# Block two: the latent rows as jobs between the steps of stick breaking

**Profiler page.** One profiled execution on the slowest core, in us unless ns is written; L12 is line 12 of the kernel. 1 busy time (PEld: TensorE's weight loads), 2 busy tenths in 40 slices (PEclk: granted clock), 3 DMA queues, 4 the chain that ended last, 5 costly groups with the idle time before them and its releaser, 6 DMA issues. The chain is left out here.

```text
span 4743.1 us, 105248 instructions
## 1 busy us (share of the span) xinstructions
PE 4102.1 (86%) x43986; PEld 3151.5 (66%) x43986; DVE 2756.3 (58%) x4726; ACT 1549.2 (33%) x2721; POOL 1498.3 (32%) x1210
## 2 busy tenths in 40 slices
PE   6999888869989799888886999599679889978898
PEld 4878688836657587678874667488436677853566
DVE  3465455556657357545556665755657656557565
ACT  1333232325542133222224552200356420025542
POOL 2233143411004323324432013655132145514213
PEclk8999999979999899899998999699899999989899
DMA  6455533261235545643324134433312443340324
GB/s 195 154 176 190 167 83 83 60 219 33 62 93 173 156 152 202 201 118 83 83 79 123 46 78 168 149 111 104 122 35 66 126 163 100 104 142 7 83 64 175
DMA packets 502686, 560.45 MB, mean 118 GB/s; under 512 B 97532, under 2 KB 397084, under 8 KB 500180
## 3 DMA queue, kind: packets, MB, share of 16 engines
q1 hardware_dynamic: 374676, 475.93, 32.2%
q10 hardware_dynamic: 127616, 78.95, 5.7%
HBM read 366.75 MB, written 192.23 MB: 118 GB/s over the span
## 5 line engine op out<-in xcount | busy, mean ns | idle before, releaser
L1096 PE MATMUL pr_acc<-hH,pr_wh 128*128 128x512 f32 (+1 forms) x1288 | 482.4, 375 | 0.0
L1097 PE MATMUL pr_acc<-hL,pr_wh 128*128 128x512 f32 (+1 forms) x1288 | 466.1, 362 | 0.0
L1098 PE MATMUL pr_acc<-hH,pr_wl 128*128 128x512 f32 (+1 forms) x1288 | 465.6, 361 | 0.0
L2660 ACT ACTIVATE an_p<-an_p,an_stat 128x1280 f32<-128x1280 f32 (+5 forms) x372 | 339.7, 914 | 162.0 <-DVE an_stat L2738 156.5
L2600 PE MATMUL an_t<-ident,an_p 128*128 128x128 f32 x2152 | 318.5, 282 | 40.5 <-ACT an_pT L2667 28.1
L2600 PEld LDWEIGHTS an_t<-ident,an_p 128*128 128x128 f32 x2152 | 235.8, 141 | 164.1 <-issue 68.0
L2693 POOL TENSOR_TENSOR an_kl<-an_k,an_kh 128x1280 fp32r<-128x1280 f32 (+3 forms) x36 | 78.5, 2181 | 833.6 <-DVE an_qh L2718 833.6
L2734 DVE CUSTOM_DVE_ANT_0 an_p<-an_s,an_mask 128x256 f32<-128x256 f32 (+8 forms) x308 | 274.8, 892 | 99.5 <-PE an_s L2583 67.1
L2091 POOL TENSOR_TENSOR rk_ml<-rk_g,rk_lmask 128x256 f32<-128x256 f32 x300 | 210.7, 729 | 357.7 <-PE rk_ps L1812 357.0
L1465 POOL TENSOR_TENSOR sp_sl<-sp_w,sp_sh 128x512 fp32r<-128x512 f32 x172 | 246.0, 1437 | 196.4 <-DVE sp_sh L1540 177.9
L2625 PE MATMUL an_oacc<-an_pT,an_v 128*64 128x512 f32 (+3 forms) x1224 | 297.9, 561 | 4.0 <-DVE an_pT L2745 1.9
(11 more groups left out here) (386 smaller groups left out, 10011.3 us busy)
## 6 DMA issues: line engine op xcount, KB each, us to landing
CHK<-ri_out SPq DMA_DIRECT2D x24, 1920.0 KB, 8.0
rk_in<-CHK SPq DMA_DIRECT2D x120, 384.0 KB, 6.5
pr_w<-in_w_in ACTq DMA_DIRECT2D x58, 512.0 KB, 3.9
UT<-pr_out SPq DMA_DIRECT2D x45, 640.0 KB, 4.3
sp_w<-in_w_in ACTq DMA_DIRECT2D x50, 512.0 KB, 5.1
U<-sp_c SPq DMA_DIRECT2D x100, 256.0 KB, 2.0
mod_w<-in_w_mod SPq DMA_DIRECT2D x16, 1024.0 KB, 7.9
mo_w<-in_w_out SPq DMA_DIRECT2D x16, 1024.0 KB, 10.2
```

The costliest lines, as they stand in the source:

```text
L1096: nc.tensor.matmul(out, wh[:, u, k, 0:m], hi, start=(k == 0), stop=False)
L1097: nc.tensor.matmul(out, wh[:, u, k, 0:m], lo, start=False, stop=False)
L1098: ins = nc.tensor.matmul(out, wl[:, u, k, 0:m], hi, start=False, stop=(k == KT - 1))
L2660: nc.scalar.activation(row, row, ACT.Exp, bias=stat[:, n % NPM, j, 1:2], scale=heads[groups[n][0]].scale, accum_out=total[:, n % 4, j:j + ...
```

**Starting point.**

| | us |
|---|---|
| median of 3 runs (lowest, highest) | 4755.05 (4751.96, 4761.22) |
| the profiled execution | 4744.87 |
| its span in the trace | 4743.1 |
| TensorE busy | 4102.1 (86%) |
| VectorE busy | 2756.3 (58%) |
| ScalarE busy | 1549.2 (33%) |
| GpSimd busy | 1498.3 (32%) |

**Computes.**

```python
proj = jnp.einsum('bsd,dc->bsc', h_res, w_in[l])
(fq, fk, fv, f_logit, sq, sk, sv, c_q, c_kv, k_rot, mq, gate) = jnp.split(proj, offsets, axis=-1)
log_f = jax.nn.log_sigmoid((f_logit + b_forget[l]).astype(jnp.float32))
f_cum = jnp.cumsum(log_f, axis=1).transpose(0, 2, 1)
...
q_mla = jnp.einsum('bsr,rc->bsc', _rms_norm_2(c_q, mla_q_norm_g[l]), w_mla_q_up[l])
q_full = jnp.concatenate([q_mla[..., :MLA_NOPE], _rope(q_mla[..., MLA_NOPE:], positions)], axis=-1)
kv_mla = jnp.einsum('bsr,rc->bsc', _rms_norm_2(c_kv, mla_kv_norm_g[l]), w_mla_kv_up[l])
k_rope = jnp.broadcast_to(_rope(k_rot, positions)[:, :, None, :], (b, s, N_MLA_HEADS, MLA_ROPE))
...
# stick breaking, for a block of 128 queries
valid = key_pos[None, :] < q_pos[:, None]
z = jnp.einsum('bhqd,bhkd->bhqk', qb, k).astype(jnp.float32) * scale
log_keep = jnp.where(valid, jax.nn.log_sigmoid(-z), 0.0)
log_tail = lax.cumsum(log_keep, axis=3, reverse=True) - log_keep
w = jnp.where(valid, jnp.exp(jax.nn.log_sigmoid(z) + log_tail), 0.0)
return jnp.einsum('bhqk,bhkd->bhqd', w.astype(v.dtype), v)
```

**Modification.**

`latent_rows` is gone. A class `LatentRows` holds its work, cut into jobs of 512 columns, as one program for each engine. Each program is divided by slot numbers: slot 2·st and slot 2·st + 1 belong to step st of stick breaking, and `side.upto(n)` runs the program up to slot n at that place in the engine's own order. The matrix products all go through the turning bank `T`, which has one job at a time: 2 of the rotated key rows, 2 + 2 of variances, 6 products for queries, 6 permutations and 8 products for keys and values. Their results go through a ring of 6 buffers. The lower parts of the split are now made by GpSimd, and the results of stick breaking are stored from 2 buffers instead of 4.

```diff
+class LatentRows:
...
+    NHF, QD, NQT, NKT, R4, RING = 4, 96, 3, 4, 32, 6
+    BANK = {6: ("rot", 0), 7: ("rot", 1), 8: ("var", 0), 10: ("var", 1), 13: ("kvar", 0), 14: ("kvar", 1),
+            16: ("q", 0, 0), 17: ("q", 1, 0), 18: ("perm", 0, 0), 19: ("q", 2, 0), 20: ("perm", 1, 0), 21: ("q", 0, 1),
+            22: ("perm", 2, 0), 23: ("q", 1, 1), 24: ("perm", 0, 1), 25: ("q", 2, 1), 26: ("perm", 1, 1), 28: ("perm", 2, 1),
+            30: ("k", 0, 0), 31: ("k", 0, 1), 32: ("k", 1, 0), 33: ("k", 1, 1), 34: ("k", 2, 0), 36: ("k", 2, 1),
+            37: ("k", 3, 0), 38: ("k", 3, 1)}
...
+    def written(self, eng, job):
+
+        eng.wait_ge(self.tt.sem, self.tt.nth(self.no[job] + 1))
+
+    def emptied(self, eng, job):
+
+        eng.wait_ge(self.tf.sem, self.tf.nth(self.no[job] + 1))
...
+        for slot, job in sorted(self.BANK.items()):
+            if job[0] in ("q", "k"):
+                yield slot
+                n = self.copies.index(job)
+                r = n % self.RING
+                self.written(act, job)
+                if n >= self.RING:
+                    act.wait_ge(self.piece[r].sem, self.piece[r].after(self.stores(r, n)))
+                nc.scalar.copy(self.ob[:, r, :], self.T[:]).then_inc(self.tf.sem, 1)
...
+    def tensor(self, pe):
+        nc, T = self.core.nc, self.T
+        for slot, job in sorted(self.BANK.items()):
+            yield slot
+            kind = job[0]
+            pe.wait_ge(self.tf.sem, self.tf.nth(self.no[job]))
+            c = job[-1]
...
+                pe.wait_ge(self.const.sem, self.const.nth(1))
+                pe.wait_ge(self.sq.sem, self.sq.nth(c + 1))
+                for k in range(2):
+                    ins = nc.tensor.matmul(T[:], self.ones[:], self.sqb[:, k, :], start=(k == 0), stop=(k == 1))
+            elif kind == "kvar":
+                pe.wait_ge(self.sq.sem, self.sq.nth(3))
+                ins = nc.tensor.matmul(T[:], self.ones[:], self.sqb[:, c, :], start=True, stop=True)
+            elif kind == "perm":
+                self.emptied(pe, ("q", job[1], c))
+                r = self.copies.index(("q", job[1], c)) % self.RING
+                ins = nc.tensor.matmul(T[:], self.pm[:], self.ob[:, r, :], start=True, stop=True)
+            else:
+                i = job[1]
+                w = slice(i * P, (i + 1) * P)
+                parts = [(self.wqH[:, k, w], self.wqL[:, k, w], k) for k in range(2)] if kind == "q" else [(self.wkH[:, w], self.wkL[:, w], 0)]
+                pe.wait_ge(self.w_lo.sem, self.w_lo.nth(2))
+                pe.wait_ge(self.lo.sem, self.lo.nth(2 * c + 2 if kind == "q" else 5 + c))
+                for j, (wh, wl, k) in enumerate(parts):
+                    nc.tensor.matmul(T[:], wh, self.xH[:, k, cols], start=(j == 0), stop=False)
+                    nc.tensor.matmul(T[:], wh, self.xL[:, k, cols], start=False, stop=False)
+                    ins = nc.tensor.matmul(T[:], wl, self.xH[:, k, cols], start=False, stop=(j == len(parts) - 1))
+            ins.then_inc(self.tt.sem, 1)
...
+        def lower(n, k, c):
+            pool.wait_ge(self.hi.sem, self.hi.nth(n + 1))
+            cols = self.half[c]
+            nc.gpsimd.tensor_tensor(self.xL[:, k, cols], self.x[:, k, cols], self.xH[:, k, cols], ALU.subtract).then_inc(self.lo.sem, 1)
+        for c in range(2):
+            yield 11 + c
+            for k in range(2):
+                lower(2 * c + k, k, c)
+        for c in range(2):
+            yield 27 + c
+            lower(4 + c, 0, c)
...
+        def rotate(job, rows, to):
+            self.written(dve, job)
+            c = job[-1]
+            n = self.turn_number(job)
+            for row in rows:
+                ins = V.tensor_tensor(tm[row:row + R4, c, :], T[row:row + R4, :], tc[row:row + R4, 1, self.half[c]], ALU.mult)
+            ins.then_inc(self.tf.sem, 1)
+            for row in rows:
+                ins = V.tensor_tensor(to[row:row + R4], to[row:row + R4], tc[row:row + R4, 0, self.half[c]], ALU.mult)
+            ins.then_inc(self.turned.sem, 1)
+            dve.wait_ge(self.turned.sem, self.turned.nth(n + 1))
+            for row in rows:
+                ins = V.tensor_tensor(to[row:row + R4], to[row:row + R4], tm[row:row + R4, c, :], ALU.add)
+            ins.then_inc(self.done.sem, 1)
+
+        def variance(job, k):
+            self.written(dve, job)
+            V.tensor_scalar(rs[:, self.half[job[1]]], T[:], 1.0 / (k * P), RMS_EPS, ALU.mult, ALU.add).then_inc(self.tf.sem, 1)
+
+        def normed(n, k, c, gain):
+            cols = self.half[c]
+            V.scalar_tensor_tensor(self.x[:, k, cols], self.x[:, k, cols], self.g[:, gain:gain + 1], rs[:, cols], ALU.mult, ALU.mult) \
+                .then_inc(self.xn.sem, 1)
+
+        def upper(n, k, c):
+            cols = self.half[c]
+            dve.wait_ge(self.xn.sem, self.xn.nth(n + 1))
+            V.tensor_copy(self.xH[:, k, cols], self.x[:, k, cols]).then_inc(self.hi.sem, 1)
...
+        for slot, job in sorted(self.BANK.items()):
+            if job[0] == "perm":
+                yield slot
+                r = self.copies.index(("q", job[1], job[2])) % self.RING
+                rotate(job, self.rope_rows(job[1]), self.ob[:, r, :])
+            if slot == 20:
+                yield slot
+                dve.wait_ge(self.rr.sem, self.rr.nth(3))
+                for c in range(2):
+                    normed(4 + c, 0, c, 2)
+            if slot == 26:
+                yield slot
+                self.written(dve, ("q", 2, 1))
+                for c in range(2):
+                    upper(4 + c, 0, c)
...
-    turns = [x for st in sorted(turning) for x in turning[st]]
+    turns = []
+    for st in range(NS + 1):
+        turns += turning.get(st, []) + [LatentRows.BANK[n] for n in (2 * st, 2 * st + 1) if n in LatentRows.BANK]
     turn_no = {x: n for n, x in enumerate(turns)}
...
-        ost = core.sb(s, "sb_o", [P, NE, HQ, P])
+        ost = core.sb(s, "sb_o", [P, 2, HQ, P])
...
+        rows = LatentRows(core, l, s, T, tt, tf)
+        rows.no = turn_no
...
+                side = Slots(rows.sync(sp_))
                 for e in range(NE):
+                    side.upto(2 * min(last_step[e] + 2, NS) - 1)
                     sp_.wait_ge(tf.sem, tf.nth(turn_no["f", e] + 1))
-                    sp_.dma_start(dst(e // NC, e % NC), ost[:, e, :, :]).then_inc(stored.sem, 16)
-                sp_.wait_ge(stored.sem, stored.after(NE))
+                    sp_.dma_start(dst(e // NC, e % NC), ost[:, e % 2, :, :]).then_inc(stored[e % 2].sem, 16)
+                side.rest()
+                for u in range(2):
+                    sp_.wait_ge(stored[u].sem, stored[u].after(NE // 2))
+                rows.landed(sp_)
...
+                side = Slots(rows.tensor(pe))
...
                 for st in range(NS):
                     for x in turning.get(st, []):
                         turn(*x)
+                    side.upto(2 * st)
                     for a in range(2):
                         sums(st, a)
                     if st + 2 < NS:
                         scores(st + 2)
+                    side.upto(2 * st + 1)
                     if st:
                         weigh(st - 1)
+                side.rest()
                 weigh(NS - 1)
...
-                        to = ost[:, x, :, :]
+                        to = ost[:, x % 2, :, :]
+                        if x >= 2:
+                            act.wait_ge(stored[x % 2].sem, stored[x % 2].after(x // 2))
                     nc.scalar.copy(to.rearrange("p b c -> p (b c)"), T[:]).then_inc(tf.sem, 1)
+                side = Slots(rows.scalar(act))
...
                     for a in range(2):
                         if st + 1 < NS:
                             log(st + 1, a)
+                        side.upto(2 * st)
                         weights(st, a)
+                    side.upto(2 * st + 1)
+                side.rest()
...
+                side = Slots(rows.gpsimd(pool))
                 for st in range(NS):
+                    side.upto(2 * st - 1)
...
+                side = Slots(rows.vector(dve))
...
                     for a in range(2):
                         if st + 1 < NS:
                             softplus(st + 1, a)
+                    side.upto(2 * st)
                     if st + 2 < NS:
                         negatives(st + 2)
+                    side.upto(2 * st + 1)
                     for e in range(NE):
                         if last_step[e] == st - 1:
                             out(e)
+                side.rest()
                 out(NE - 1)
     n = 2 * NS
...
         core.release()
-        latent_rows(core, l)
-        stick_breaking(core, 2, rows("U2", S_Q, P, P), rows("U2", S_K, P, P), rows("U2", S_V, P, P),
+        stick_breaking(core, l, 2, rows("U2", S_Q, P, P), rows("U2", S_K, P, P), rows("U2", S_V, P, P),
```

(6 more changed lines are left out.)

344 lines of the change are left out of this document (185 added, 159 removed).

**Forecast.** It took TensorE to bound stick breaking's long steps and the loop VectorE, ScalarE, VectorE the short ones. Removing 120.6 us and adding 66 gave 54.6 us less: 4700 us, range 4676 to 4726.

**Effect.** The edit cost 0.63% of the run time.

The changed kernel takes 4786.86 us (median of 5; 4783.78 to 4788.24) against 4755.05: ratio 1.0063, 95% interval 1.0048 to 1.0078. It is slower by 31.8 us, where 54.6 us less were forecast.

A forecast was written before the change was run, and what follows sets the result against it.

The forecast's parts named there:

- What the change removes: Latent stage of each block-two layer, with its start and end: 60.3 us gone, twice, 120.6 us in all.
- What it adds to stick breaking: Latent work placed in stick breaking: 25 us of VectorE's work plus 8 us of waits, 33 us a layer, 66 in all.
- The waits, taken at 8 us: In stick breaking: waits for the single turning bank and for the loads at the start, 8 us a layer.
- The work, taken at two thirds of VectorE's: In stick breaking: of VectorE's added 37 us, an estimated two thirds, 25 us a layer, lie in the path.
- TensorE's work, for which the sum had no term: In stick breaking: 29.5 us added to TensorE's 109.6 makes 139 in a stage of 130, at least 9 us a layer.
- The strongest rival in the forecast: Every job costs full time on TensorE and VectorE in turn: 133 us against 120.6, kernel 4767 us; chance of slower 0.03.

**Why the prediction was wrong.**

The forecast was 4700 us with a range of 4676 to 4726; the kernel took 4786.86.

- **What the change removes.** The forecast took off the old stage with its start and end, 60.3 us a layer. Measured: 59.3. Right.
- **What it adds to stick breaking. This step failed.** The forecast put 33 us a layer: 25 us, two thirds of VectorE's 37 us of added work, as lying in the path, and 8 us of waits. The 23 steps of a layer grew by 76.0 and 75.0 us. VectorE's busy time grew by 42.9 us and its idle time by 32.9; TensorE's busy time grew by 42.5 us, where the forecast had 29.5. Two times 59.3 saved and two times 75.5 added make the kernel slower by 32, as measured (31.8).
- **The waits, taken at 8 us.** Each engine runs one list in order. A latent job that waits for another engine holds up the stick-breaking operation behind it, and its one step feeds the next. With two jobs a step in one bank, steps 9 and 10 took 9.91 us each where they had taken 5.60 and 5.06: the bank was emptied only after VectorE's softplus. With that one read moved ahead of the softplus, they took 8.15 and 7.51 us, TensorE busy throughout. With the other waits also moved (an earlier load, GpSimd's subtractions two slots later, the gate's functions one step later, VectorE's copy of finished results ahead of its latent jobs) and no work left out, the 23 steps took 183.9 in place of 199.8 us and the kernel 4752.25, equal to before. So 16 us a layer are waits of order, twice what was forecast for all waits, and they are the size of the whole loss.
- **The work, taken at two thirds of VectorE's.** 60 us a layer stay without those waits. Part of it is VectorE's work: with 19.4 us of VectorE's busy time taken out, the steps got 16.2 us shorter, five sixths of it and not two thirds, and the kernel went to 4725.90 us. TensorE's clock rose from 0.89 to 0.94 with that cut and its busy time fell by 7.9 us, so the 16.2 us may hold some of the clock. Left out while the waits were still there, the rotation's last two operations gave less: 2.7 us for 7.0 us of busy time in steps 9 to 14. The forecast let 12 of the 37 us run in VectorE's idle time. In the steps before, 33.6 of its 35.7 idle us were waits for ScalarE's logarithm, which waits for VectorE in its turn; a job ahead of that logarithm's input can shift such a wait and not fill it.
- **TensorE's work, for which the sum had no term.** The forecast read that TensorE was the bound in the long steps, but took its 29.5 us of products only as a lower bound, 9 us a layer, and put VectorE's work alone in the sum. Before the change TensorE was busy for 27.75 of 27.8 us in steps 7 to 11. In steps 9 and 10, once the bank was given back early, TensorE was busy throughout, and leaving out VectorE's work did not shorten them: 15.7 us in place of 10.7, all of it TensorE's.
- **The clock.** TensorE's granted clock over the 23 steps fell from 0.94 to 0.86. After its wait of 8.2 us in step 6 it was granted 0.50, the lower of its two levels, and two products of 256 columns took 1.22 us, against 0.65 us for the same two at full clock in the kernel before. The Trainium skill, "TensorE: Matmul & The Clock Gate", section "HAM oscillation — how this bites in real kernels", tells of a kernel in which waits for loads between groups of products brought the clock down each time. The trace agrees as far as the low clock behind the wait of 8.2 us goes.
- **Softplus beside GpSimd.** Softplus on 512 columns took 1.76 us where it started 0.05 us after GpSimd's running sum, and 0.69 us where no GpSimd operation ran. The Trainium skill, "SBUF — State Buffer", section "Who interferes with whom", says that a VectorE instruction with two SBUF inputs contends with a GpSimd instruction that reads SBUF, and that the order of issue decides which one is blocked. The trace agrees, as the softplus ended 0.55 us after GpSimd's 1.26 us operation. This explains none of the loss: it happened before the change too (1.34 and 1.53 us instead of 0.69 in steps 7 and 8), and the softplus operations of the 23 steps took 30.1 us in sum before and 31.0 after. With the waits of order removed they took 35.0.
- **Did the interleaving hide anything?** Yes, but less than it had to. With all jobs run ahead of the first step in the same pieces, they took 105.3 us a layer; between the steps they add 75.5, so 30 us were hidden. 9.5 of the 105.3 us are a wait for loads, and TensorE was busy for 60.3 of them at 0.52 of its clock. The old stage, with four double banks and pieces of 1024 columns, took 60.3 us in all, with TensorE busy for 35.7 at 0.82. The strongest rival in the forecast, each job's full time on TensorE and VectorE in turn, 66.5 us a layer, named the right side and was itself too low by 9 us.

The main cause, then: between the steps of stick breaking the latent work added 75.5 us a layer, more than the 59.3 us that its own stage and its start had cost. 16 of the 75.5 us were avoidable waits between in-order queues; removing them alone brought the kernel to 4752.25 us, equal to before. Another 16 went away with 19.4 us of VectorE's work. What the last 44 us (167.7 less 123.8) are made of was not taken apart. In them VectorE's busy time is 29.9 us above what it was before and TensorE's 31.6 us, and 5 of the 44 are shown to be TensorE's, in steps 9 and 10.

**What to carry to other kernels.**

Idle time of an engine inside a loop of dependent steps need not be room for more work: ask whether a job placed there is ahead of what ends the next wait, and count its full time if it is. Do so for each engine that a job uses: in steps that TensorE already fills, its products count too, and a job for another engine does not stand alone in the sum. When jobs of another stage are put between steps, give the shared buffer back before anything that waits, and put no job ahead of a short operation that others need unless its own inputs are long there. Before merging a stage, count what it costs in the new form by itself; here 105.3 us in place of 60.3 already said that 45 us had to be hidden before anything was won.

**What the runs showed that was not expected.**

- Steps 9 and 10 took 9.91 or 9.92 us in both layers, and step 9 still did with most of the rotation gone. A length that does not move when work is taken away points at another engine or a ring; here it was a ring, as the early release of the bank showed.
- With all jobs ahead of the steps, 90 us of them ran at a granted clock of 0.52, with TensorE busy for 56. With the jobs between the steps the clock was 0.86.
- Beside an early load, moving GpSimd's job two slots later took away TensorE's wait of 8.2 us and gained nothing to speak of in the steps (193.8 us before, 193.6 after): the longest wait in a step need not be the one that sets it.
